# Mixing the three dilated groups pair by pair inside the attention loop

## What was changed

The mixing moves into the attention loop. When the last unit of a pair has its exponentials, the maxima and sums of groups 1 and 2 are transposed to rows of PSUM, ScalarE copies them with the tokens in natural order, and they are transposed back (`B_stats`, `B_back`). A share is formed as `exp(m - max m) * l`, divided by the sum of these over the groups, so no logarithm is taken. The shares are transposed and spread pair by pair (`B_alpha`, `B_spread`), and the products are summed in place in `B_q`. All of this stands in `among(i)`, which every engine calls in each step of the loop. In the loop the new TensorE results take their banks from the same pair, 4 and 5, as the turns. For the last pair, the part after `B_back` stands between the first tiles of `bout` and uses banks 6 and 7. `B_selp` grows from 4 to 12 matrices and is loaded during the loop; `B_perm` is gone.

```diff
             B_v = sb(c, "B_v", [128, 4, 1536])
-            B_stat = sb(c, "B_stat", [128, 2, 3, 4, 8])
+            B_stat = sb(c, "B_stat", [128, 4, 2, 2, 8])
+            B_nat = sb(c, "B_nat", [128, 4, 3, 2, 8])
+            B_top = sb(c, "B_top", [128, 4, 3, 8])
...
+        B_rows = qsum
+        B_a3, B_pc = diag[:, :].bitcast(BF16)[:, 0:512], diag[:, :].bitcast(BF16)[:, 512:896].rearrange("p (n c) -> p n c", n=4)
+        B_selp = [sqs[i][:, 0:384].bitcast(BF16).rearrange("p (n s) -> p n s", n=6) for i in range(2)]
+        B_share, B_rest = (sqs[i][:, 384:480].rearrange("p (n g h) -> p n g h", n=4, g=3) for i in range(2))
...
+                    spec["among"](i)
                     if i >= 3:
                         weighted(units[i - 3])
                     if 2 <= i <= n + 1:
...
+            def B_stats(p, kind):
+                b = take(kind, "stats", p)
+                q.wait_ge(*free[b])
+                q.wait_ge(*s_exp["B", B_units[4 * p + 3].jobs[-1].n])
+                q.wait_ge(*s_zero["B"])
+                for r in range(4):
+                    i = e.transpose(ps[b][0:32, 128 * r:128 * r + 128], B_stat[:, r, :, :, :].rearrange("p g w h -> p (g w h)"),
+                                    ident[:, :])
+                i.then_inc(*s_stats(p))
+                free[b] = s_soft["rows", p]
+            def B_back(p, kind):
+                b = take(kind, "back", p)
+                q.wait_ge(*free[b])
+                q.wait_ge(*s_soft["rows", p])
+                for n in range(4):
+                    i = e.transpose(ps[b][:, 32 * n:32 * n + 32], B_rows[0:32, 128 * n:128 * n + 128], ident[0:32, 0:32])
+                i.then_inc(*s_back(p))
+                free[b] = s_soft["nat", p]
+            def B_alpha(p, kind):
+                b = take(kind, "alpha", p)
+                q.wait_ge(*free[b])
+                q.wait_ge(*s_step["pieces", "B", p])
+                for n in range(4):
+                    i = e.transpose(ps[b][:, 0:256].bitcast(BF16)[0:96, 128 * n:128 * n + 128], B_pc[:, n, :], identb[:, :])
+                i.then_inc(*s_alpha(p))
+                free[b] = s_soft["alpha", p]
+            def B_spread(p, g, kind):
+                b = take(kind, "spread", p, g)
+                q.wait_ge(*free[b])
+                q.wait_ge(*s_soft["alpha", p])
+                q.wait_ge(*d_selp[p // 2]["selp"])
+                e.matmul(ps[b][:, :], B_selp[p // 2][0:96, 3 * (p % 2) + g, :], B_a3[0:96, :], start=True,
+                         stop=True).then_inc(*s_spread((p, g)))
+                free[b] = s_step["spread", p, g]
+            def B_among(i):
+                for p in range(4):
+                    n = i - 4 * p - 3
+                    if n == 2:
+                        B_stats(p, "turn")
+                    if n == 3:
+                        B_back(p, "turn")
+                    if n == 5:
+                        B_alpha(p, "turn")
+                    if n in (6, 7) and p < 3:
+                        B_spread(p, 0 if n == 6 else 2, "turn")
+                        if n == 6:
+                            B_spread(p, 1, "turn")
...
-            b = take("main", "perm")
-            q.wait_ge(*free[b])
-            q.wait_ge(*d_perm["perm"])
...
-            project(ST["bout"], xhalf, lambda k: s_xlo["bmix", k], lambda m: s_x["bout", m])
+            def B_last(g):
+                return lambda: B_spread(3, g, "side")
+
+            project(ST["bout"], xhalf, lambda k: s_xlo["bmix", k], lambda m: s_x["bout", m],
+                    {4: [lambda: B_alpha(3, "side")], 6: [B_last(0), B_last(1)], 8: [B_last(2)]})
...
                         negated(units[i])
+                    spec["among"](i)
                     if 1 <= i <= n:
                         normalized(units[i - 1])
...
-                return tuple(B_stat[:, w, u.g, a0:a1, j.h] for w in range(2))
+                if u.g == 0:
+                    return tuple(B_nat[:, a0:a1, 0, w, j.h] for w in range(2))
+                return tuple(B_stat[:, a0:a1, u.g - 1, w, j.h] for w in range(2))
+            def chained(p, n, i):
+                i.then_inc(*s_step(("lse", p, n)))
+                q.wait_ge(*s_step["lse", p, n])
+            def B_below(p):
+                h = slice(2 * p, 2 * p + 2)
+                top = B_top[:, :, 0, h]
+                q.wait_ge(*s_soft["nat", p])
+                chained(p, "top", e.reduce_max(top, B_nat[:, :, :, 1, h].rearrange("p n g h -> p n h g"), AX))
+                e.tensor_tensor(B_share[:, :, :, h], B_nat[:, :, :, 1, h],
+                                B_top[:, :, 0:1, h].broadcast_to([128, 4, 3, 2]),
+                                ALU.subtract).then_inc(*s_step(("lse", p, "below")))
+            def B_shares(p):
+                h = slice(2 * p, 2 * p + 2)
+                share, rest = B_share[:, :, :, h], B_rest[:, :, :, h]
+                def piece(n):
+                    return B_pc[:, :, 32 * n:32 * n + 24].rearrange("p n (g h) -> p n g h", g=3)[:, :, :, h]
+                q.wait_ge(*s_soft["shares", p])
+                chained(p, 0, e.tensor_tensor(share, share, B_nat[:, :, :, 0, h], ALU.mult))
+                chained(p, 1, e.reduce_sum(B_top[:, :, 1, h], share.rearrange("p n g h -> p n h g"), AX))
+                chained(p, 2, e.reciprocal(B_top[:, :, 2, h], B_top[:, :, 1, h]))
+                chained(p, 3, e.tensor_tensor(share, share, B_top[:, :, 2:3, h].broadcast_to([128, 4, 3, 2]), ALU.mult))
+                q.wait_ge(*s_zero["B2"])
+                chained(p, 4, e.tensor_copy(piece(0), share))
+                chained(p, 5, e.tensor_tensor(rest, share, piece(0), ALU.subtract))
+                chained(p, 6, e.tensor_copy(piece(1), rest))
+                chained(p, 7, e.tensor_tensor(rest, rest, piece(1), ALU.subtract))
+                e.tensor_copy(piece(2), rest).then_inc(*s_step(("pieces", "B", p)))
+            def B_mix(p, g):
+                o = B_q[:, 4 * g + p, :]
+                q.wait_ge(*s_spread[p, g])
+                q.wait_ge(*s_ohi["B", 4 * g + p])
+                e.tensor_tensor(o, o, bank("spread", p, g)[:, :], ALU.mult).then_inc(*s_step(("spread", p, g)))
+                if g:
+                    q.wait_ge(*s_step["spread", p, g])
+                    if g == 2:
+                        q.wait_ge(*s_step["mix", p, 1])
+                    e.tensor_tensor(B_q[:, p, :], B_q[:, p, :], o, ALU.add).then_inc(*s_step(("mix", p, g)))
+            def B_split(p):
+                q.wait_ge(*s_xhi["bmix", p])
+                e.tensor_tensor(xs[:, p, 1, :], B_q[:, p, :], xs[:, p, 0, :].bitcast(F32),
+                                ALU.subtract).then_inc(*s_xlo(("bmix", p)))
+            def B_among(i):
+                for p in range(4):
+                    n = i - 4 * p - 3
+                    if n == 3:
+                        B_below(p)
+                    if n == 4:
+                        B_shares(p)
+                    if n == 6:
+                        B_mix(p, 0)
+                        B_mix(p, 1)
+                    if n == 7:
+                        B_mix(p, 2)
+                    if n == 8:
+                        B_split(p)
...
-            q.wait_ge(*s_soft["lse"])
-            e.tensor_tensor(B_lse[:, :, :, :], B_stat[:, 0, :, :, :], B_stat[:, 1, :, :, :], ALU.add).then_inc(*s_step("lse"))
-            q.wait_ge(*s_perm["perm"])
...
-            chained(e.tensor_tensor(top, top, B_lse[:, 2, :, :], ALU.max), 2)
+            B_split(2)
+            B_shares(3)
             for g in range(3):
-                i = e.tensor_tensor(B_lse[:, g, :, :], B_lse[:, g, :, :], top, ALU.subtract)
-            i.then_inc(*s_step(("lse", "below")))
-            q.wait_ge(*s_soft["shares"])
...
-                                ALU.subtract).then_inc(*s_xlo(("bmix", p)))
+                B_mix(3, g)
+            B_split(3)
...
+            def B_rows_out(p):
+                q.wait_ge(*s_stats[p])
+                if p:
+                    q.wait_ge(*s_back[p - 1])
+                e.activation(B_rows[0:32, :].rearrange("p (i r) -> p r i", r=4),
+                             bank("stats", p)[0:32, :].rearrange("p (r i) -> p r i", r=4),
+                             ACT.Copy).then_inc(*s_soft(("rows", p)))
+            def B_nat_out(p):
+                q.wait_ge(*s_back[p])
+                if p:
+                    q.wait_ge(*s_step["pieces", "B", p - 1])
+                e.activation(B_nat[:, :, 1:3, :, :].rearrange("p n g w h -> p n (g w h)"),
+                             bank("back", p)[:, 0:128].rearrange("p (n c) -> p n c", n=4),
+                             ACT.Copy).then_inc(*s_soft(("nat", p)))
+            def B_shares(p):
+                share = B_share[:, :, :, 2 * p:2 * p + 2]
+                q.wait_ge(*s_step["lse", p, "below"])
+                e.activation(share, share, ACT.Exp).then_inc(*s_soft(("shares", p)))
+            def B_alpha_out(p):
+                q.wait_ge(*s_alpha[p])
```

(111 more changed lines are left out.)

## What the kernel has to compute

```python
def dilated_branch(q, k, v, dil, slopes):
    ...                                   # blocks of 128 steps, dilation dil
    s = jnp.where(valid[None, :, None, None], s + bias, -jnp.inf)
    m = jnp.max(s, axis=-1, keepdims=True)
    p = jnp.exp(s - m)
    l = jnp.sum(p, axis=-1, keepdims=True)
    o = jnp.einsum("bnrhij,bnjrhd->bnirhd", (p / l).astype(v.dtype), vv)
    lse = (m + jnp.log(l))[..., 0]
    ...
    return o, lse

for g, (window, dil) in enumerate(((128, 1), (512, 4), (2048, 16))):
    o_g, lse_g = dilated_branch(q[:, :, g], kv[:, :, 0, g], kv[:, :, 1, g], dil, slopes[g])
    outs.append(o_g)
    lses.append(lse_g)
alpha = jax.nn.softmax(jnp.stack(lses, axis=0), axis=0)
o = jnp.sum(alpha[..., None] * jnp.stack(outs, axis=0), axis=0)
x = x + o.reshape(B, S, B_OUT_WIDTH) @ b_w_out[bl]
```

## Baseline

| what | value |
|---|---|
| measured time, median of 3 (lowest, highest) | 2793.33 us (2791.22, 2797.87) |
| the profiled execution, its own time | 2791.0 us |
| its span in the profile | 2789.1 us |
| granted TensorE clock, mean of the span | 0.988 |
| TensorE busy | 2713.6 us (97%) |
| VectorE busy | 1393.6 us (50%) |
| ScalarE busy | 981.7 us (35%) |
| attention loop of the dilated layer | about 874 to 958 us of the span |
| from its end until `bout` runs without a break | 957.8 to 992.2 us |

### Its profile

One profiled execution on the slowest core, in us unless ns is written; L12 is line 12 of the kernel. 1 busy time (PEld: TensorE's weight loads), 2 busy tenths in 40 slices (PEclk: granted clock), 3 DMA queues, 4 the chain that ended last, 5 costly groups with the idle time before them and its releaser, 6 DMA issues.

```text
span 2789.1 us, 30927 instructions
## 1 busy us (share of the span) xinstructions
PE 2713.6 (97%) x12406; PEld 2182.9 (78%) x12406; DVE 1393.6 (50%) x2223; ACT 981.7 (35%) x1546; POOL 120.5 (4%) x147
## 2 busy tenths in 40 slices
PE   7999999999999789999998899999999999999999
PEld 6877888888888668888874588888888678888887
DVE  5355673664424477557557644434453155544342
ACT  3254442342225644334433532223322242422231
POOL 2000000000001100000010000000020220000000
PEclk9999999999999889999999899999999999999999
DMA  4301233232221013322321023222333022233222
GB/s 142 105 24 31 91 96 106 88 103 95 91 98 53 29 61 101 104 91 91 116 94 38 9 92 105 99 91 91 98 98 122 30 76 91 97 100 98 91 94 88
DMA packets 65583, 238.33 MB, mean 85 GB/s; under 512 B 7408, under 2 KB 7536, under 8 KB 65184
## 3 DMA queue, kind: packets, MB, share of 16 engines
q1 hardware_dynamic: 63648, 229.38, 25.1%
q0 software_dynamic: 1792, 6.98, 0.7%
HBM read 234.23 MB, written 2.10 MB: 85 GB/s over the span
## 4 chain that ended last, share of the span: by engine, by line
PE 93%; DVE 4%; ACT 2%; issue 1%; DMA 0%; POOL 0%; SPq 0%; DVEq 0%; ACTq 0%
PE ps L421 28%; PE ps L423 28%; PE ps L422 28%; PE ps L523 3%; PE ps L556 2%; PE ps L764 1%; PE ps L537 1%; PE ps L751 1%; PE ps L526 0%; PE ps L498 0%; ACT m_B_P L1569 0%; PE ps L484 0%; DVE m_wsp L802 0%; ACT m_E_P L1569 0%; DMA m_x<-in_xT 0%
## 5 line engine op out<-in xcount | busy, mean ns | idle before, releaser
L421 PE MATMUL ps<-m_xs,m_wsp 128*128 128x512 f32 x2232 | 879.1, 394 | 22.2 <-DVE m_xs L813 11.2
L423 PE MATMUL ps<-m_xs,m_wsp 128*128 128x512 f32 x2232 | 871.2, 390 | 0.0
L422 PE MATMUL ps<-m_xs,m_wsp 128*128 128x512 f32 x2232 | 871.2, 390 | 0.0
L1467 ACT ACTIVATE m_wsp<-m_raw 128x1024 fp32r<-128x1024 f32 x429 | 447.1, 1054 | 807.2 <-PE ps L423 766.1
L802 DVE TENSOR_TENSOR m_wsp<-m_raw,m_wsp 128x1024 fp32r<-128x1024 f32 x429 | 519.5, 1226 | 209.7 <-ACT m_wsp L1467 209.3
L421 PEld LDWEIGHTS ps<-m_xs,m_wsp 128*128 128x128 f32 x2232 | 420.7, 188 | 116.2 <-issue 19.9
L422 PEld LDWEIGHTS ps<-m_xs,m_wsp 128*128 128x128 f32 x2232 | 421.0, 189 | 89.5 <-issue 3.0
L423 PEld LDWEIGHTS ps<-m_xs,m_wsp 128*128 128x128 f32 x2232 | 420.6, 188 | 88.5
L852 DVE TENSOR_TENSOR m_x<-m_x,ps 128x512 f32<-128x512 f32 x104 | 71.2, 688 | 328.4 <-PE ps L423 328.4
L423 PE MATMUL ps<-m_wsp,m_xs 128*128 128x512 f32 x320 | 125.8, 393 | 0.0
L421 PE MATMUL ps<-m_wsp,m_xs 128*128 128x512 f32 x320 | 125.7, 393 | 0.0
(11 more groups left out here) (317 smaller groups left out, 3388.5 us busy)
## 6 DMA issues: line engine op xcount, KB each, us to landing
m_raw<-in_w SPq DMA_DIRECT2D x429, 512.0 KB, 3.3
m_x<-in_xT SPq DMA_DIRECT2D x4, 512.0 KB, 9.6
m_B_bias<-in_biasB POOLq DMA_DIRECT2D x8, 256.0 KB, 3.1
out<-m_x SPq DMA_DIRECT2D x8, 256.0 KB, 2.0
m_B_perm<-in_perm POOLq DMA_DIRECT2D x1, 1024.0 KB, 5.1
m_O_D<-in_decay POOLq DMA_DIRECT2D x1, 1024.0 KB, 5.1
m_A_sel<-in_sel POOLq DMA_DIRECT2D x1, 512.0 KB, 3.8
m_E_sel<-in_sel POOLq DMA_DIRECT2D x1, 512.0 KB, 3.7
```

Of the source, the lines that this page charges most:

```text
L421: e.matmul(out, lh, rh, start=first, stop=False)
L422: e.matmul(out, lh, rl, start=False, stop=False)
L423: return e.matmul(out, ll, rh, start=False, stop=final)
L1467: e.activation(wsp[n % NSP][:, 0, :], raw[n % NRAW][:, :], ACT.Copy).then_inc(*s_hi(n))
```

## Expected

The prediction took TensorE to bound the kernel and summed 2793.3 us, less 29 us gained behind the loop, plus 21 us lost in it, to 2785 us, with 2772 to 2800 us to hold 8 times in 10.

## On the chip

| | before | after |
|---|---|---|
| median of 9 runs | 2792.12 us (2790.36 to 2797.87) | 2786.41 us (2784.37 to 2788.29) |
| span of the profiled execution | 2789.1 us | 2783.7 us |

What follows compares the result with a forecast made beforehand.

Steps and rivals of the forecast that it cites:

- Step 1: Behind the attention loop: the serial chain of permutation load, tiny matmuls and VectorE operations leaves the path, gaining about 29 us.
- Step 2: In the attention loop: TensorE gets about 2.5 us more per pair, roughly 9 us; its 8.65 us without work absorb only part.
- Step 3: In the attention loop: VectorE gets about 6.5 us more per pair, but has 35 us free.
- Step 4: In the loop: a step's second turn waits for ScalarE's copy behind its exponentials, 1 to 3 us in about eight steps.
- the growth of the loop: In the attention loop: new work and waits together lengthen it by about 21 us.
- the wait for banks: In the loop: 1 to 3 us in each of about eight steps holding a new result, partly replacing existing idle time.
- The forecast of slower: Every such loop step waits the full VectorE and ScalarE round trip: loop +37 us, 2801 us; chance of over 0.2% slower 0.18.

## Review

### Why the prediction came true, and which terms were off

**The main cause.** The change hides the serial mixing behind attention work: behind the loop 57.4 us became 27.65 us, a gain of 29.8 us. It gives back 25.7 us in the loop, which grew from 89.8 to 115.5 us. Of these, 17.3 us are the price of the shared PSUM banks: with the new results in the four banks of the scores instead of the two of the turns, and nothing else changed, the loop took 98.2 us and the kernel 2767.09 us. The other 8.4 us are TensorE's own new work. Hence 2786.41 us, in the range of 2772 to 2800 us and 1.4 us from the 2785 us that were forecast. That it came so close is partly luck. The forecast gain was 8 us and the measured one is 5.7 us, with the loss in the loop 4.7 us larger than forecast; and the forecast started from 2793.3 us, where nine runs of the kernel before have a median of 2792.12 us. The gain of 0.21% also lies just past the 0.2% that parted a gain from no change in the forecast, and its interval (0.11% to 0.31%) holds that border.

**Step 1: the chain behind the loop leaves the path, worth about 29 us.** Right: 29.8 us. The forecast counted 34.4 us from the end of the loop to unbroken `bout`, less 2 us for the 9 matmuls done meanwhile and 3 us left for the last pair. The last pair really left about 1.1 us of idle time, 0.84 us ahead of its alpha transposes and 0.23 us for the last of `bout`'s four inputs, and the time of its few transposes and spreads. The granted clock was part of it: 0.59 and 0.62 in the two halves of that stretch before, so mostly 1.2 of 2.4 GHz, with TensorE waiting 5.13 us for the permutation load and then for VectorE, and 1.00 behind the loop of the kernel after. The Trainium skill, TensorE: Matmul & The Clock Gate, "Loop structure matters more than you think", says that long waits for DMA between matmuls let TensorE go cold, while VectorE's copies out of PSUM beside dense matmuls do not. Both agree with these rows: 0.59 with the load on the path, and 1.00 where the sums of `bout` are read out of PSUM beside its matmuls.

**Step 2: TensorE gets about 9 us more work in the loop.** Right: its busy time there rose by 9.1 us, and with the bank waits gone the loop kept 8.4 us of growth. The forecast expected the idle time of the old loop to take some of it. With the bank waits gone it took none: the old loop idled 9.5 us, and the loop with the scores' banks idles 9.7 us.

**Step 3: VectorE's 6.5 us more for each pair are harmless, since it has room.** Half right. VectorE was not the limit: its busy time in the loop rose by 16.5 us, from 53.5 to 70.0 us of 115.5, and putting the normalization ahead of the new work did not help but brought the kernel to 2791.81 us. But its place in the path was put at nothing, and it was not nothing: its products empty banks that TensorE waits for, 4.3 us in the loop, and with the products later in VectorE's order these waits were 9.2 us.

**Step 4: the second turn of a step waits for a copy that ScalarE makes behind its exponentials.** Right in mechanism: turns wait 12.1 us, in six waits, for the copies of statistics, transposed-back statistics and alpha, the longest 3.0 us, and the timeline shows eight exponentials ahead of a 0.25 us copy. With these copies ahead of the exponentials the kernel took 2773.24 us, and the waits fell to 2.1 us. But this is only half of it: the other 11.4 us of bank waits were not in the forecast's mechanism. Above all, the alpha transposes waited 6.6 us for the copies of earlier turns, and the transposes of the statistics 3.2 us for VectorE's products.

**The term that was off: the growth of the loop, put at 21 us and measured at 25.7.** The term that was too small is the wait for banks. The forecast took 1 to 3 us in each of about eight steps, so 16 us in the middle. The trace has 15 such waits of 1.6 us on average, 23.5 us in all, and by the program 11 steps of the loop hold a new result, not eight. That existing idle time would absorb part of them was right: TensorE's idle time rose by only 16.6 us, from 9.5 to 26.1, because the weighted sums now wait 1.5 us for turned copies instead of 8.2 us. With 9.1 us of new work the 16.6 us are the 25.7 us of growth. Three smaller effects offset the error in the total: the loop began 0.7 us earlier, the stretch behind it was 0.8 us better, and the kernel before was 1.2 us faster than the start of the sum. The forecast of slower, 2801 us with every such step waiting a full round trip and the loop grown by 37 us, did not come: no wait for a bank was longer than 3.0 us.

**What dropping the permutation and the logarithm was worth.** Nothing that can be measured, in the order pair by pair that the change brings. With all of the new arithmetic behind the loop the kernel took 2791.26 us, ratio 0.9997 (0.9987 to 1.0006) to the kernel before: the 12.1 us of load and permutation matmuls were replaced by rounds of 9.5 us for each pair, and TensorE ran at clock 0.55 meanwhile.

### What to carry to other kernels

Work moved from a serial stretch into a busy loop is paid twice there, by its own busy time and by the buffers it borrows, so ask of every borrowed PSUM bank which engine empties it and what stands ahead of that copy in the engine's program. Here it paid to borrow from the scores, which have four banks to rotate through and free one once VectorE has read it, and not from the two banks of the turns: this one word was worth some 19 us, over three times the gain of the change. Whether the number of banks or the engine that empties them made it so is not shown. Keeping the turns' banks and moving ScalarE's copies ahead of its exponentials was worth 13 us; the two together were not run. The Trainium skill, Perfetto Trace Analysis, "Optimization Strategy", calls a gap that repeats on the engine that should be saturated a possible sign of too few SBUF or PSUM buffers, and suggests to interleave regimes that have different limits; the gap before the second turn, 8.5 us in three waits, one for each of the first three pairs, and the 29.8 us gained behind the loop agree with both.

### What was not expected of the hardware

The clock fell inside the loop. In the kernel before it was 0.98 over the loop; after, 0.88. The first of these rows holds one of the 3 us bank waits, the second the 5 us behind it:

```profile
900.00:905.00 5.00, 1.97 (x12) 1.76 (x10) 1.62 (x8) 4.53 (x20) 0.00 (x0) 0.99 0.00 0
905.00:910.00 5.00, 5.00 (x35) 4.60 (x35) 3.10 (x23) 1.46 (x7) 1.87 (x3) 0.67 0.00 0
```

Over the 5 us with the wait the granted clock was 0.99; it fell to 0.67, a stretch at 1.2 GHz among 2.4 GHz, just when TensorE was busy without a break again. In the kernel before both of these stretches ran at 1.00. Over the loop it cost little: 606 matmuls were busy 89.40 us at 0.88 and 88.49 us with the scores' banks at 0.95; with VectorE's new work moved behind its normalization they were busy 92.32 us at 0.86. The Trainium skill, TensorE: Matmul & The Clock Gate, "A second HAM failure mode: psum-queue depth-cycling", describes a bf16 kernel whose clock moves between its two levels because TensorE idles briefly between groups of matmuls while it cycles through PSUM banks. Here too it moved between the two, and it was lower with more idle time, 0.88 with 26.1 us in the loop against 0.95 with 9.7 us; no run here shows that the cycling itself is the cause.

Also, the order of writing doubles the time of a ScalarE copy. In the kernel after, its copies of 128x512 fp32 sums out of PSUM took 0.58 us (median of four, group 0) where they are written in order, and 1.11 us (median of eight, groups 1 and 2) where they are written four elements apart to bring the tokens into natural order. The copy of the transposed statistics, only 32 partitions of 512 elements but reordered in the same way, took 1.09 us (median of four).
